# A fused mLSTM, pooling and MLP decoder layer: state loads ahead of row stores, the sample chain in parts, and two w_down blocks in another place

## The diff under test

The loads of the sample state (`cload`) at i = 5 are issued in parts: blocks 7 to 10 ahead of the first x1 row store, 11 to 14 between the two stores, 15 where all nine had been. On PE and DVE `s_qc(0)` and `s_qc(1)` come one place earlier. At i = 6 `s_out` goes ahead of `wp(6, 0)` and is cut into parts on ACT and DVE (`s_out`, `s_out2`, the norm, `s_xn`); the load of GAs goes ahead of the second row store, and the store of the samples' x1 ahead of the first five w_up loads. `fT` and `hn2T` move by 2176 bytes, so that fT no longer overlaps the first 16 KB of the sample buffers; w_down blocks 6 and 7 get that place and are loaded ahead of w_up 5 to 7. The squares of tile 0 wait for the store of the samples' x1 only from the fourth pair on. In i = 4 the qd masks on POOL, and `s_tq`, `s_small_c`, `s_small2` come later. At the end of the mixer `mup(0, 8)` goes ahead of `hh(14); hh(15)` and `mup(0, 9)` ahead of `yo(7, ...)`.

```diff
@@ -206,9 +206,10 @@
         Wup = hv(0, 32768).rearrange("p (b k n) -> p b k n", b=8, k=8)
-        Wdn = hv(65536, 32768).rearrange("p (k n) -> p k n", k=32)
-        fT = hv(131072, 32 * TT).rearrange("p (m t) -> p m t", m=32)
-        hn2T = [hv(147456 + 4096 * i, 8 * TT).rearrange("p (k t) -> p k t", k=8) for i in range(2)]
+        DN_AT = [65536 + 8192 * d for d in range(6)] + [SR, SR + 8192]
+        Wdn = [hv(a, 4096).rearrange("p (k n) -> p k n", k=4) for a in DN_AT]
+        fT = hv(SR + 16384, 32 * TT).rearrange("p (m t) -> p m t", m=32)
+        hn2T = [hv(SR + 32768 + 4096 * i, 8 * TT).rearrange("p (k t) -> p k t", k=8) for i in range(2)]
         RES = [RS[0], RS[1]]
@@ -233,7 +234,7 @@
         pooledT_s = sb("pooledT_s", [128, 4, NS], BF16)
         sms = sb("sms", [NS, 80])
-        parts = [fv(155648, 512), Cst[:, :, :].rearrange("p h c -> p (h c)")[:, 0:512]]
+        parts = [fv(SR - 2048, 512), Cst[:, :, :].rearrange("p h c -> p (h c)")[:, 0:512]]
         keep_wk = mbig[:, 0:64].rearrange("p (h b) -> p h b", h=4)
@@ -459,7 +460,7 @@
                     w.wait_ge(*at(f"lddn{m // 4}"))
                     w.wait_ge(*at("sqf_d" if (m // 2) % 2 == 0 else "sqf_p", t, m // 2))
-                    ins = e.matmul(bk, lhsT=fT[:, m, r * 128:(r + 1) * 128], rhs=Wdn[:, m, half * 512:(half + 1) * 512], start=(n == 0), stop=(n == 31))
+                    ins = e.matmul(bk, lhsT=fT[:, m, r * 128:(r + 1) * 128], rhs=Wdn[m // 4][:, m % 4, half * 512:(half + 1) * 512], start=(n == 0), stop=(n == 31))
                 ins.then_inc(*up("P_DN", t, r, half))
...
@@ -596,6 +597,8 @@
                 if i == 3:
                     s_in()
+                if i == 5:
+                    s_qc(0)
                 num(c0); upd(c0)
@@ -604,13 +607,11 @@
                     mod(ITER_MODS[i][0])
                 if i == 5:
-                    s_qc(0)
+                    s_qc(1)
                 if i > 0:
                 if i == 3:
                     s_z()
-                if i == 5:
-                    s_qc(1)
                 num(c1); upd(c1)
@@ -622,8 +623,8 @@
                     modx(ITER_MODS[i][0])
                     mod(ITER_MODS[i][1])
-                if i == 4:
-                    s_tq()
+                if i == 6:
+                    s_out()
                 wp(i, 0)
@@ -631,6 +632,8 @@
                     if len(ITER_MODS[i]) > 2:
                         mod(ITER_MODS[i][2])
+                if i == 4:
+                    s_tq()
                 if i == 5:
@@ -645,16 +648,14 @@
                     zu(i + 1, 0)
                     zu(i + 1, 1)
-                if i == 6:
-                    s_out()
                 if i + 2 < NTILE:
                 elif more:
                     xt2(0)
+            mup(0, 8)
             hh(14); hh(15)
-            mup(0, 8)
+            mup(0, 9)
             yo(7, 0); yo(7, 1)
-            mup(0, 9)
             rot["of"] = 8
@@ -917,10 +918,19 @@
                     w.wait_ge(*at("P_Ys", half))
                     square(S(64 + half, 65 + half), bank_of("P_Ys", half)[0:NS, :], NS, 512, "s", half)
+
+            def s_out2():
                 w.wait_ge(*at("ss", "s"))
                 rstd(S(66, 67), S(66, 67), NS, "s")
+
+            def s_x1():
                 w.wait_ge(*at("x1s"))
-                s_norm("x1", xs)
+                for half in range(2):
+                    square(S(64 + half, 65 + half), xs[:, half * 512:(half + 1) * 512], NS, 512, "sx1", half)
+
+            def s_x2():
+                w.wait_ge(*at("ss", "sx1"))
+                rstd(S(66, 67), S(66, 67), NS, "sx1")
@@ -984,11 +994,15 @@
                 if i == 3:
                     s_gates()
+                if i == 6:
+                    s_out()
                 pout(i, 0)
                 if i == 5:
                     s_sig()
+                if i == 6:
+                    s_out2()
                 hscale(i)
@@ -997,19 +1011,21 @@
                 else:
                     relu(0, 6); relu(0, 7)
+                if i == 6:
+                    s_x1()
                 if more:
                     uu(i + 1, 1)
                 if i == 6:
-                    s_out()
+                    s_x2()
                 if i + 2 < NTILE:
                 elif more:
                     aff2(0)
+            relu(0, 8)
             hh(14); hh(15)
-            relu(0, 8)
+            relu(0, 9)
             yo(7, 0); yo(7, 1)
-            relu(0, 9)
             for u in range(10, 16):
@@ -1212,7 +1228,9 @@
                     w.wait_ge(*at("P_DN", t - 1, 1, 1))
                 else:
-                    w.wait_ge(*at("o_x1s")); w.wait_ge(*at("xns", 1)); w.wait_ge(*at("ldgas"))
+                    w.wait_ge(*at("xns", 1)); w.wait_ge(*at("ldgas")); w.wait_ge(*at("P_mv", NS - 1))
+                    if u >= 3:
+                        w.wait_ge(*at("o_x1s"))
                 e.tensor_tensor(out=fT[:, 2 * u:2 * u + 2, :], in0=two(b), in1=two(b), op=ALU.mult).then_inc(*up("sqf_d", t, u))
@@ -1382,9 +1400,12 @@
                 w.wait_ge(*at("sq", "s", 1))
                 e.tensor_tensor(out=S(66, 67), in0=S(64, 65), in1=S(65, 66), op=ALU.add).then_inc(*up("ss", "s"))
+
+            def s_out2():
                 w.wait_ge(*at("rs", "s", 1)); w.wait_ge(*at("yg", "s", 1))
                 e.scalar_tensor_tensor(out=xs, in0=xs_row, scalar=S(66, 67), in1=xs, op0=ALU.mult, op1=ALU.add).then_inc(*up("x1s"))
-                s_norm("x1")
+
+            def s_xn():
                 w.wait_ge(*at("rs", "sx1", 1)); w.wait_ge(*at("x1s"))
@@ -1425,8 +1446,6 @@
                 if i == 3:
                     s_in()
-                if i == 4:
-                    s_small_c()
                 if i == 6:
@@ -1463,7 +1482,7 @@
                     s_small()
                 if i == 4:
-                    s_small2()
+                    s_small_c()
                 if i in ITER_MODS:
@@ -1473,6 +1492,10 @@
                 if i == 3:
                     s_small_b()
+                if i == 4:
+                    s_small2()
+                if i == 6:
+                    s_out()
                 if i in ITER_MODS:
@@ -1482,13 +1505,15 @@
                 if i == 5:
                     s_qc(2)
+                if i == 6:
+                    s_out2()
                 htok(i)
                     e.tensor_copy(out=wfix[:, :], in_=sel[:, 0:NS]).then_inc(*up("sel2"))
                 if i == 6:
-                    s_out()
+                    s_norm("x1")
                 if not more:
@@ -1497,6 +1522,7 @@
                 elif more:
                     aff2(0)
+                    s_xn()
             sqf(0, 8)
...
@@ -1646,11 +1674,6 @@
                 for n in CASTS[i][2:3]:
                     cast(n)
-                if i == 4:
-                    w.wait_ge(*at("qwT")); w.wait_ge(*at("gst1", 11)); w.wait_ge(*at("P_MX", 11))
-                    for h in range(4):
-                        e.affine_select(out=qd[:, h, :, :], in_=qTs[:, h, :].unsqueeze(2).to_broadcast([128, NS, NS]), pattern=[[1, NS], [-1, NS]],
-                                        compare_op=ALU.is_equal, fill=0.0, base=0, channel_multiplier=0).then_inc(*up("qd", h))
                 if i > 0:
@@ -1658,6 +1681,11 @@
                 if i + 1 < NTILE:
                     weights(c0 + 2); weights(c0 + 3)
+                if i == 4:
+                    w.wait_ge(*at("qwT")); w.wait_ge(*at("gst1", 11)); w.wait_ge(*at("P_MX", 11))
+                    for h in range(4):
+                        e.affine_select(out=qd[:, h, :, :], in_=qTs[:, h, :].unsqueeze(2).to_broadcast([128, NS, NS]), pattern=[[1, NS], [-1, NS]],
+                                        compare_op=ALU.is_equal, fill=0.0, base=0, channel_multiplier=0).then_inc(*up("qd", h))
             sqf(0, 7)
@@ -1778,10 +1806,19 @@
                     for b in range(7):
                         cload(b)
+                if i == 5:
+                    for b in range(7, 11):
+                        cload(b)
                 if i > 0:
                     xstore(i - 1, 0)
+                if i == 5:
+                    for b in range(11, 15):
+                        cload(b)
                 if i < 3:
                     ada(ADAS[i][0])
+                if i == 6:
+                    w.wait_ge(*at("tn", 9)); w.wait_ge(*at("P_th"))
+                    e.dma_start(out=GAs, in_=gscr[0][0:NS, :]).then_inc(*up("ldgas", by=16))
                 if i > 0:
@@ -1816,17 +1853,18 @@
                     e.dma_start(out=n_s[:, :], in_=n0s).then_inc(*up("o_ns", by=16))
                 if i == 5:
-                    for b in range(7, 16):
-                        cload(b)
+                    cload(15)
                 if i == 6:
-                    w.wait_ge(*at("tn", 9)); w.wait_ge(*at("P_th"))
-                    e.dma_start(out=GAs, in_=gscr[0][0:NS, :]).then_inc(*up("ldgas", by=16))
+                    w.wait_ge(*at("x1s"))
```

(19 more changed lines are left out.)

## The computation

```python
def _layer(x, c, C0, n0, m0, buf, pos0, w_ada, b_ada, g_pre1, g_post1, w_in, ..., w_out, g_pre2, g_post2, w_up, w_down):
    mod = silu(c) @ w_ada + b_ada
    sh1, sc1, ga1, sh2, sc2, ga2 = jnp.split(mod[:, None, :], 6, axis=-1)
    hn = _rmsnorm(x, g_pre1) * (1.0 + sc1) + sh1
    z = hn @ w_in                                    # q, k, v, o, ig, fg, u
    ...
    h, C1, n1, m1 = _mlstm_sequence(qh, kh, vh, logf, igh, C0, n0, m0)
    h = _rmsnorm(h, g_head) * sigmoid(o)
    p_out, buf1 = _pool_mixer(u, buf, pos0, w_pool, pool_scale)
    mix = concat([h, p_out]) @ w_out
    x = x + ga1 * _rmsnorm(mix, g_post1)             # x1
    hn2 = _rmsnorm(x, g_pre2) * (1.0 + sc2) + sh2
    f = square(relu(hn2 @ w_up)) @ w_down            # 1024 -> 4096 -> 1024
    x = x + ga2 * _rmsnorm(f, g_post2)
    return x, C1, n1, m1, buf1
```

## Baseline

| | |
|---|---|
| time, median of 3 runs | 995.07 us (993.47 to 1092.64) |
| the profiled execution: its own time | 998.96 us |
| span of its slowest core (core 7) | 997.4 us |
| spans of the 8 cores | 970.2 to 997.4 us |
| TensorE matmul (PE) busy | 834.4 us, 84% of the span |
| DVE / ACT / POOL busy | 344.6 / 365.9 / 329.8 us |
| mean granted TensorE clock, die 0 / die 1 | 0.927 / 0.925 |
| moved by DMA | 151.17 MB, mean 152 GB/s |

### One profiled run, no edit

How to read it: one execution, slowest core, us unless ns; L and a number is a source line. 1 busy time by engine, 2 the same in 40 slices (tenths; PEclk the granted TensorE clock), 3 DMA queues, 4 the chain that set the end, 5 groups by cost and what they waited for, 6 DMA issues and landing times.

```text
span 997.4 us, 16926 instructions; the slowest of 8 cores (970.2 to 997.4 us)
## 1 busy us (share of the span) xinstructions
PE 834.4 (84%) x6014; PEld 542.3 (54%) x6014; DVE 344.6 (35%) x637; ACT 365.9 (37%) x824; POOL 329.8 (33%) x327
## 2 busy tenths in 40 slices
PE   2577688988877754786768899999999999999997
PEld 1155254645544532544445487485766758486673
DVE  2133353746644631634233221233223222322211
ACT  2055354544463623555233132233232323333221
POOL 2003434454533641353443021025151422425220
PEclk9589898989988887987889899999999999999999
DMA  9979777995996866579469920133315051422301
GB/s 278 332 235 297 167 190 252 253 210 159 159 245 97 204 106 179 128 107 264 164 226 247 183 96 2 66 110 105 118 43 180 10 172 43 129 94 64 106 1 42
DMA packets 52465, 151.17 MB, mean 152 GB/s; under 512 B 6116, under 2 KB 31332, under 8 KB 46480
## 3 DMA queue, kind: packets, MB, share of 16 engines
q1 hardware_dynamic: 49728, 122.65, 39.9%
q0 software_dynamic: 1440, 19.01, 14.9%
q10 hardware_dynamic: 1216, 8.45, 2.6%
HBM read 147.40 MB, written 38.94 MB: 187 GB/s over the span
## 4 chain that ended last, share of the span: by engine, by line
PE 56%; DMA 23%; DVE 6%; POOL 5%; issue 5%; ACT 3%; SPq 1%; DVEq 0%; ACTq 0%; POOLq 0%
PE psum L462 22%; PE psum L452 20%; DMA area<-w_ada 9%; DMA area<-muscr 3%; PE psum L325 3%; DMA muscr<-MA 2%; DMA x1s_scr<-area 2%; PE psum L294 2%; DMA area<-wb_dn 2%; POOL area L1561 2%; PE psum L432 2%; DMA gscr<-area 2%; DMA area<-sC 1%; DMA area<-gscr 1%; POOL area L1576 1%
## 5 line engine op out<-in xcount | busy, mean ns | idle before, releaser
L462 PE MATMUL psum<-area 128*128 128x512 bf16 x1024 | 226.3, 382 | 8.1 <-DMA area<-wb_dn 6.6
L452 PE MATMUL psum<-area 128*128 128x256 bf16 x2048 | 230.3, 276 | 1.9 <-ACT area L861 1.9
L452 PEld LDWEIGHTS psum<-area 128*128 128x128 bf16 x2048 | 202.3, 99 | 30.0 <-issue 3.2
L462 PEld LDWEIGHTS psum<-area 128*128 128x128 bf16 x1024 | 100.4, 98 | 128.6 <-issue 13.2
L1593 POOL TENSOR_TENSOR area<-area 128x512 bf16<-128x512 f32 x64 | 68.3, 1068 | 308.4 <-ACT area L861 288.6
L861 ACT ACTIVATE area<-psum 128x512 f32<-128x512 f32 x128 | 75.7, 596 | 131.0 <-PE psum L452 128.2
L683 ACT ACTIVATE junk<-psum 128x512 bf16<-128x512 f32 (+1 forms) x68 | 40.5, 596 | 203.9 <-PE psum L462 177.3
L325 PE MATMUL psum<-area 128*128 128x256 bf16 x768 | 97.2, 287 | 11.1 <-ACT area L694 5.0
L1216 DVE TENSOR_TENSOR area<-area 128x512 bf16<-128x512 f32 x64 | 45.2, 706 | 150.8 <-ACT area L861 138.8
L325 PEld LDWEIGHTS psum<-area 128*128 128x128 bf16 x768 | 77.3, 103 | 28.1 <-issue 15.5
L333 PE MATMUL psum<-area 128*128 128x512 bf16 x256 | 68.1, 419 | 17.3 <-DVE area L1190 7.6
(11 more groups left out here) (248 smaller groups left out, 959.6 us busy)
## 6 DMA issues: line engine op xcount, KB each, us to landing
area<-w_ada SPq DMA_DIRECT2D x12, 2048.0 KB, 18.2
area<-x_p SPq DMA_DIRECT2D x32, 512.0 KB, 7.4
area<-x1scr SPq DMA_DIRECT2D x32, 512.0 KB, 6.1
area<-w_in SPq DMA_DIRECT2D x5, 2048.0 KB, 23.2
area<-muscr ACTq DMA_DIRECT2D x8, 1024.0 KB, 13.1
wb_up<-w_up POOLq DMA_DIRECT2D x8, 1024.0 KB, 15.6
x1scr<-area SPq DMA_DIRECT2D x16, 512.0 KB, 10.2
area<-sC SPq DMA_DIRECT2D x32, 256.0 KB, 5.1
```

What stands on the lines that cost most here:

```text
L452: ins = e.matmul(bk[:, mm * TT:(mm + 1) * TT], lhsT=Wup[:, mb, k, c0:c0 + 128], rhs=hn2T[t % 2][:, k, :], start=(k == 0), stop=(k == 7))
L462: ins = e.matmul(bk, lhsT=fT[:, m, r * 128:(r + 1) * 128], rhs=Wdn[:, m, half * 512:(half + 1) * 512], start=(n == 0), stop=(n == 31))
```

## Expected

The prediction took TensorE, busy 84% of the span, as the bound, so its idle time counts. It summed 17 + 8 + 3 - 4 = 24 us, so 995 - 24 = 971 us, range 955 to 989 us.

## Timing with the edit

Run time went down by 1.4%.

| | before | after |
|---|---|---|
| time, median | 1000.83 us (4 runs, lowest 993.47) | 981.38 us (4 runs, lowest 980.12) |
| ratio after to before | | 0.986, 95% interval 0.9828 to 0.9892 |
| spans of the 8 cores in the profiled execution | 970.2 to 997.4 us, median 987.2 | 954.9 to 992.1 us, median 972.8 |

Of 995 us the ratio makes 13.9 us (995 x 0.0108 = 10.7 to 995 x 0.0172 = 17.1 us by the interval). The ratio compares only executions in which neither die ran slow, so it is not that of the two medians, and as the profiled execution of the changed kernel was such a slow one (993.88 us, with cores 6 and 7 at a granted clock of 0.905 and 0.906 where the others had 0.919 to 0.939), its rows are shown for core 0, on the other die.

What follows compares the result with a forecast made beforehand.

Steps and rivals of the forecast that it cites:

- The wait for the state: Mixer's second half, TensorE idle 22.1 us: issuing blocks 7 to 10 ahead of the stores removes about 17 us.
- The store of the samples' x1: Issued behind five w_up loads, it delays POOL and DVE; moved early, 8 us of TensorE's waits come back.
- The end of the mixer: Waits of 6.6 us for w_down and 1.5 us for squares: early blocks and two up-projections save perhaps 3 us.
- The sample chain ahead of tile 6's heads: GAs load serves a DVE chain ahead of tile 6's heads and htok; two PSUM banks wait: 4 us lost.

Runs made afterwards that it cites:

- both main parts undone: Changed kernel with state blocks 7 to 15 behind both row stores again and the samples' x1 store behind the first five w_up loads: 1006.5 us, ratio 1.0027.

## Review

### Why the kernel got 14 us faster and not 24

The prediction had the right direction and two of its three places of gain, with a gain of 24 us (971 us); measured were 14 us (ratio 0.986). Cause of what was measured: the store of the samples' x1, issued ahead of the w_up loads, took 13 us out of the end of the mixer, and the earlier state loads took 7 us out of tile 5's turn (i = 5). That the kernel as a whole shows 14 and not 20 us was not tied to one place (see the sum below).

**The wait for the state, put at 17 us of gain: 7 us. This is the step that failed.** The prediction took it that the nine loads came late because they stood behind two row stores, and left 5 us of wait for block 11 and later, which still stood behind one of them; it had no term for the time from issue to landing. Measured were 13.0 us of wait in front of block 11 in core 0 (10.8 to 17.7 us in the eight cores). The block had been issued at 358.33 us, within 1 us of its buffer coming free, and landed 27.3 us later; before the change it had been issued at 379.89 us and landed 6.6 us later, at 386.53 us. What it stood beside were casts: three of w_down, 1 MB of result and 2 MB of source each, are issued in tile 5's turn on GpSimd's queue, and the two issued at 357.8 and 365.2 us landed at 373.2 and 384.5 us; blocks 11 to 14 landed right behind the second, at 385.67 to 388.24 us, and their four issues had spread over 24.05 us. With the three casts cut to two rows each, in the same order of loads and stores, the four issues took 2.63 us, TensorE waited for them in none of the 8 cores, the turn of tile 5 took 42.7 instead of 55.9 us, and the kernel's ratio to the one before was 0.9734. With the casts kept and the two stores moved behind all the loads it took 51.6 us (ratio 0.9815). So the order was worth 4 us more and the casts 13. As the casts were cut in all 8 cores, it stays open whether the core's own DMA engines or something that the cores share ran short. With the loads put back where they had been the turn took 60.6 us and the ratio was 0.9925: the part is worth 5 to 7 us, not 17. The rows before the change had a sign of it: the nine issues took 22.61 us there too, from 372.21 us on.

The Trainium skill, "DMA: Bandwidth & Descriptors", section "Queues, rings and completion order", says that each DMA engine takes turns between the queues that have work for it, a whole packet at a time. The traces agree in that another queue's casts slow the loads of this one. From 358 to 386 us in core 0 the cast queue had 96 packets of 22 KB (2.10 MB) and 56.5% of the engines' time, the sync engine's queue 3142 packets of 0.7 KB (2.11 MB) and 28.4%; that the larger packets give the casts the larger share would follow, but no run here changed the size of packets.

**The store of the samples' x1, put at 8 us: 13 us.** The mechanism was right. The store had stood behind 5 MB of w_up and took 23.4 us to land in core 7; GpSimd waited 19.8 us for it with tile 7's pooling windows behind, and VectorE 12.0 us. With only this store and its waits put back, GpSimd waited 21.4 us again in core 2, the stretch from tile 7's scores to the first down-projection took 79.3 us (79.2 before, 66.2 after), and the ratio was 1.0011. The size was too small: 8 us were taken out of three TensorE waits (6.4, 4.5 and 1.9 us in core 7), and the 6.7 us in front of tile 6's transposes were not in the sum at all. In core 0, TensorE's waits in this stretch were 7.5, 7.2, 4.6, 1.9 and 1.5 us before, 22.7 us in all, and 3.3, 2.2, 2.0, 1.8 and 1.0 us after, 10.3 us. With only the store put back, its delay showed in one place, a wait of 14.9 us in core 2 (11.6 and 11.8 us in cores 0 and 7) in front of the second half of tile 6's output projection. The wait in front of tile 6's transposes did not come back then: it was due to the samples' small vectors in VectorE's list, which the change cuts into parts. The kernel gained nothing from that alone (ratio 1.0011), since the late store was then waited for longer; whether the early store would give the whole 13 us with the sample chain in one piece was not tested.

**The end of the mixer, put at 3 us: no gain.** The early w_down blocks were to shorten the wait for the last ones. The rest of MLP tile 0 took 33.2 us before and 34.9 after in the median, but that is a middle of two groups: four cores took about 31 us in both kernels, and the four that wait for w_down took 35 to 40 us before (waits of 2.4 to 6.6 us) and 39 to 43 after (5.7 to 9.7 us). In both kernels these are one core of each neighbouring pair (0 and 1, 2 and 3, 4 and 5, 6 and 7), each time the one that reaches its first down-projection later, counted from its own first instruction. That points to something that the two cores of a pair share; what it is was not tested. In core 0, which waits, the share of the DMA engines from 490 to 530 us was 1.00. That loading two blocks a little earlier only orders the same bytes differently fits this, and so does the run with the two loads put back behind w_up: its wait in core 0 was 5.4 us against 5.7, and its ratio 0.9769.

**The sample chain ahead of tile 6's heads, put at 4 us of loss: nothing.** The turn of tile 6 took 51.2 us before and 51.0 after; GAs left at 423.46 us, ahead of the second row store, and no wait for it shows in core 0, where VectorE had waited 4.2 us for it in core 7 before.

**The sum.** -7.0 - 13.0 - 0.2 - 0.1 + 1.4 + 1.3 + 1.7 = -15.9 us in the medians of the cores, 14.4 us between their median spans and 13.9 us by the ratio. The three positive terms are not losses that the runs show: the stretch up to tile 4, which the change does not touch, took 282.3 to 289.2 us in eight traced kernels, and the other two vary by 3 to 4 us between kernels with the same code there. One cost of the change is plain, in a place for which the prediction had no term: moved later in i = 4, the samples' products with the pooling weights made TensorE wait 5.5 to 6.1 us for VectorE in every core, where it had waited 2.3 to 2.5 us; the turn did not get clearly longer for it (51.6 us before, 53.0 after, 51.7 with both main parts undone). What the single parts cost when undone, 6.5 and 15 us by their ratios, is 21.5 us together, more than the 14. Undone together they gave 1.0027 (0.9975 to 1.0079), so the rest may cost 2.7 us and the uncertainties of the ratios, 3 to 5 us each, cover what remains; it was not settled further. The time is that of the slowest of 8 cores, and these reach tile 4 between 277.0 and 296.0 us within one execution, a spread wider than the gain.

### What to carry to other kernels

A load that lands late behind other issues has two possible causes, its place in the issue list and the load on the DMA engines; before pricing a new place, read the share of every queue in that stretch and how long the issues themselves take, because an early issue helps only by what the engines have free: in core 0 block 11 was issued 22 us earlier after the change (358.33 against 379.89 us) and landed 1 us earlier (385.67 against 386.53 us). A small store at the end of a queue that others wait for is worth moving even where its own wait shows on an engine that is not the bottleneck: follow what stands behind it in that engine's list, and count every wait of the bottleneck in the stretch. When the bottleneck comes sooner to a stretch that waits for weights, look there for part of the gain: in the four cores that waited for w_down, the wait was 2.4 to 6.6 us before and 5.7 to 9.7 us after. And before a small difference of a stretch is called a loss, compare it with the same stretch in executions of other kernels that share its code.

### What the runs showed of the hardware

- An issue of the sync engine can be long: of the 16 state loads, 256 KB each, in core 0 of the changed kernel the shortest issue took 0.38 us, the median 1.0 us and the longest 14.7 us. That one began at 367.65 us, with a cast of GpSimd's queue in flight and the DMA engines' share at 0.83 (366 to 374 us) and 0.88 (374 to 386 us). With the casts cut the median was 0.59 us and the longest 6.9 us.
- Loads in flight beside casts landed with them: in core 0 the cast issued at 365.2 us landed at 384.5 us and the four loads issued at 358.33 to 367.65 us landed at 385.67 to 388.24 us; with the casts cut the same four landed 5.9 to 6.3 us after their issue.
- TensorE's granted clock, whose levels are 1.2 and 2.4 GHz, fell during the wait for the state, and a shorter wait was not given back whole. In core 0 before, with a wait of 20.4 us, it was 0.70 of full speed over 383 to 388 us and 1.00 over 388 to 393 us, so most of the slow time lay inside the wait, and the turn had 38.48 us of matmuls. In the changed kernel, with a wait of 13.0 us, it was 0.50, the lower level, over 386 to 391 us, behind the wait, and the same matmuls took 40.44 us: 7.4 us less waiting made the turn 5.5 us shorter. With no wait the turn had 38.47 us of matmuls at a mean clock of 0.96.
